# Half of an output projection moved between the last blocks of a banded attention, and sums moved behind a weight split

### Which function is being tuned?

```python
def _swa(x, w_q, sinks, w_o, k_band, v_band, rel_bias):
    ...
    q = (x @ w_q).reshape(B, nb, BLOCK, SWA_KV_HEADS, G, SWA_HEAD_DIM)
    s = jnp.einsum('bnqkgd,bnjkd->bnkgqj', q, k_band).astype(jnp.float32) * SWA_HEAD_DIM ** -0.5
    ...
    s = jnp.where(mask[None, :, None, None], s + bias, -jnp.inf)
    m = jnp.maximum(s.max(-1), sink)
    p = jnp.exp(s - m[..., None])
    denom = p.sum(-1) + jnp.exp(sink - m)
    p = (p / denom[..., None]).astype(x.dtype)
    o = jnp.einsum('bnkgqj,bnjkd->bnqkgd', p, v_band).reshape(B, S, SWA_Q_HEADS * SWA_HEAD_DIM)
    return o @ w_o
...
x = _layernorm(alpha * x + y, ln_mix_g[l], ln_mix_b[l])
```

### What was edited?

In the attention, the features of Y are turned two at a time behind the values of blocks 8, 9 and 12, and the last two behind block 15. The banks C are used for it, so the next block's weights wait until VectorE has made the low parts. The first four features' products of each token tile (`output_part`) go to B0 behind the values of blocks 10, 11 and 13, and half ahead, half behind in block 12; VectorE adds them into X (`output_taken`). The next two features' products (`output_first`) go to A behind blocks 14 and 15 and the end, and the last two features' products follow for all token tiles. The remaining residual add takes X unscaled. In the feed-forward network, the loop of VectorE is unrolled, and each step of the common sums stands behind a split. Two private semaphores are replaced by shared ones.

```diff
--- before.py
+++ after.py
@@ -44,7 +44,7 @@
     ("wo0", 4, 3, 0, 4, 2, 0),
     ("mlp0", 41, 3, 32, 4, 2, 16),
     ("swa", 6, 9, 4, 32, 1, 5),
-    ("ot", 0, 1, 2, 2, 0, 0),
+    ("ot", 0, 0, 0, 0, 0, 0),
     ("wo1", 4, 3, 0, 4, 2, 0),
     ("mlp1", 41, 2, 32, 0, 2, 16),
     ("pre", 0, 1, 0, 4, 0, 0),
@@ -410,6 +410,7 @@
         return st[:, at:at + n]
 
     CONSTS_N, ROWS_N = 11, 9
+    OUT_TURNS, OUT_PARTS, LAST_BLOCK = {8: (0, 1), 9: (2, 3), 12: (4, 5)}, {10: 0, 11: 1, 12: 2, 13: 3}, SWA_KV * T - 1
 
     block = ctx.enter_context(nc.Block())
 
@@ -993,7 +994,7 @@
         tokens(c0 + 2, slot(c0 + 2), XH, XL, 0, KD, 256, ra)
         pe.wait_ge(s_("swa_k"), 1)
 
-        def query_part(p):
+        def query_part(p, ks=range(4)):
 
             g, m, half = 1 + p // 4, p // 2 % 2, p % 2
             c = c0 + 2 + g
@@ -1004,9 +1005,9 @@
                 pe.wait_ge(b_free[0], rb // 2 + 2)
             elif half == 0:
                 pe.wait_ge(s_("swa_q"), p // 2)
-            for k in range(4 * half, 4 * half + 4):
+            for k in (4 * half + x for x in ks):
                 r = mm3(B[0][:], wh[:, k, tok(m)], wl[:, k, tok(m)], XH[:, k, :], XL[:, k, :], k == 0, k == KD - 1)
-            if half:
+            if half and ks[-1] == 3:
                 r.then_inc(chunk_done if m else feat_done, 1)
 
         def block_scores(j):
@@ -1030,6 +1031,8 @@
         def block_weights(j):
             z = j % 2
             pe.wait_ge(s_("swa_p"), j + 1)
+            if j - 1 in OUT_TURNS:
+                pe.wait_ge(s_("ot_lo"), OUT_TURNS[j - 1][1] + 1)
             for kb in range(2):
                 pe.wait_ge(c_free[kb], (n0 + 1 - kb) // 2 + j)
                 todo = [(h, kb) for h in range(4)] if j % T else [(2 * kb, 0), (2 * kb + 1, 0)]
@@ -1056,17 +1059,69 @@
         block_scores(1)
         query_part(0)
         query_part(1)
+        def output_turn(k):
+
+            pe.wait_ge(s_("swa_y"), (8, 8, 12, 16)[k // 2])
+            for t in range(T):
+                r = nc.tensor.transpose(C[k % 2][:, tok(t)], Y[:, t, tok(k)], ident[:])
+            r.then_inc(turned, 1)
+
+        def output_products(bank, t, ks, first, last):
+
+            c = BASE["wo1"][0] + ks[0] // 4
+            pe.wait_ge(lo_ready, c + 1)
+            pe.wait_ge(s_("ot_lo"), ks[-1] + 1)
+            wh, wl = grid(WH[slot(c)], 4, 512), grid(WL[slot(c)], 4, 512)
+            for k in ks:
+                r = mm3(bank[:], YH[:, k, tok(t)], YL[:, k, tok(t)], wh[:, k % 4, :], wl[:, k % 4, :],
+                        first and k == ks[0], last and k == ks[-1])
+            return r
+
+        def output_part(t, ks):
+
+            if ks[0] == 0:
+                pe.wait_ge(*((s_("wo_x"), T + t) if t else (s_("swa_q"), 6)))
+            r = output_products(B[0], t, ks, ks[0] == 0, ks[-1] == 3)
+            if ks[-1] == 3:
+                r.then_inc(chunk_done if t == T - 1 else s_("wo_f"), 1)
+
+        def output_first(t):
+
+            pe.wait_ge(a_free[t], BASE["wo1"][1])
+            output_products(A[t], t, (4, 5), True, False)
+
+        def filling(j, ks):
+
+            if j + 2 < 12:
+                query_part(j + 2, ks)
+            elif j in OUT_PARTS:
+                output_part(OUT_PARTS[j], ks)
+            else:
+                output_first(j - 14)
+
         for j in range(SWA_KV * T):
             block_weights(j)
             if j + 2 < SWA_KV * T:
                 block_scores(j + 2)
-            if j + 2 < 12:
-                query_part(j + 2)
+            if j < 10 or j == 12:
+                filling(j, (0, 1) if j in OUT_TURNS else (0, 1, 2, 3))
             block_values(j)
-        pe.wait_ge(s_("swa_y"), SWA_KV * T)
-        b_all_free(BASE["ot"][2])
-        transposed("ot", Y)
-        tokens_half(BASE["wo1"][0], 0, BASE["wo1"][1], YH, YL, ready_of("ot"))
+            if j in OUT_TURNS:
+                for k in OUT_TURNS[j]:
+                    output_turn(k)
+                filling(j, (2, 3))
+            elif j >= 10:
+                filling(j, (0, 1, 2, 3))
+        pe.wait_ge(s_("wo_x"), 2 * T)
+        output_first(2)
+        output_turn(6)
+        output_turn(7)
+        output_first(3)
+        for k in (6, 7):
+            for t in range(T):
+                r = output_products(A[t], t, (k,), False, k == 7)
+                if k == 7:
+                    r.then_inc(chunk_done if t == T - 1 else tok_done, 1)
         tokens_edge(BASE["wo1"][0] + 2, BASE["wo1"][1] + 1, YH, YL, "ln2", normed("ln2"))
         pre_done = lambda t: (s_("pre_n"), t + 1)
         mlp("mlp1", "ln2", normed("ln2"), "pre", pre_done)
@@ -1335,7 +1390,7 @@
             pe.wait_ge(common_done, 3)
             for kh in range(2):
                 nk = min(4, tiles - 4 * kh)
-                pe.wait_ge(s_("ffn_y"), 4 * kh + nk)
+                pe.wait_ge(mlp_lo, 16 + 4 * kh + nk)
                 tokens(c, slot(c), YH, YL, 4 * kh, nk, 512, ra, kh == 0, kh == 1)
                 c += 1
         pe.wait_ge(lo_ready, c + 1)
@@ -1628,6 +1683,11 @@
                                      accum_out=stat(W_SUM + 4 * z + h))
             nc.scalar.activation(stat(W_ES + 4 * z, 4), stat(W_ES + 4 * z, 4), ACT.Exp).then_inc(s_("swa_p"), 1)
 
+        def output_high(k):
+
+            act.wait_ge(turned, turn("ot", k + 1))
+            copy(YH[:, k, :], C[k % 2][:]).then_inc(turned_hi, 1)
+
         block_exp(0)
         split(c0 + 4)
         query(1, 0).then_inc(s_("swa_q"), 1)
@@ -1637,12 +1697,15 @@
             copy(dst, C[0][:, 0:512 if j % T else 256]).then_inc(c_free[0], 1)
             if j + 1 < SWA_KV * T:
                 block_exp(j + 1)
+            for k in OUT_TURNS.get(j, ()):
+                output_high(k)
             if j % 2 and j + 2 < 12:
                 g, m = 1 + (j + 2) // 4, (j + 2) // 2 % 2
                 query(g, m).then_inc(s_("swa_q"), 1)
             if j in (2, 6, 10):
                 split(c0 + 5 + j // 4)
-        hi_transposed("ot", YH)
+        output_high(6)
+        output_high(7)
         splits(BASE["wo1"][0] + 1, 2)
         norm_edge("ln2", 2, BASE["mlp1"][0])
         mlp("mlp1")
@@ -1986,7 +2049,7 @@
                 split(c + 2, 2, i)
                 for m in range(2):
                     act.wait_ge(b_free[m], use + 2 + i * 2)
-                    copy(YH[:, ds(i * 2 + m, 1), :].rearrange("p a n -> p (a n)"), PROD_T[:, m, :]).then_inc(s_("ffn_hi"), 1)
+                    copy(YH[:, ds(i * 2 + m, 1), :].rearrange("p a n -> p (a n)"), PROD_T[:, m, :]).then_inc(mlp_hi, 1)
             c, f0, use = c + tiles, f0 + tiles, use + tiles
             for j in range(4):
                 split(c + 1)
@@ -2387,7 +2450,7 @@
                 for t in range(T):
                     wait_tok(dve, t, g0 + h, c0 + 2 * h + 1)
                     y, x = (v[:, t, 512 * h:512 * h + 512] for v in (Y, X))
-                    if name == "wo0" and h == 0:
+                    if h == 0:
                         tt(y, x, A[t][:], ALU.add).then_inc(a_free[t], 1)
                     else:
                         stt(y, x, ALPHA, A[t][:], ALU.mult, ALU.add).then_inc(a_free[t], 1)
@@ -2502,6 +2565,17 @@
             inv = stat(W_INV + 4 * z, 4).rearrange("p (e q) -> p e q", e=2).unsqueeze(3).broadcast_to([P, 2, 2, 64])
             tt(y, B[1][:, 0:256].rearrange("p (e q d) -> p e q d", e=2, q=2), inv, ALU.mult).then_inc(s_("swa_y"), 1)
 
+        def output_low(k):
+
+            dve.wait_ge(turned_hi, turn("ot", k + 1))
+            tt(YL[:, k, :], C[k % 2][:], f32(YH[:, k, :]), ALU.subtract).then_inc(s_("ot_lo"), 1)
+
+        def output_taken(t):
+
+            dve.wait_ge(*((chunk_done, BASE["wo1"][0] + 1) if t == T - 1 else (s_("wo_f"), T - 1 + t + 1)))
+            x = X[:, t, 0:512]
+            stt(x, x, ALPHA, B[0][:], ALU.mult, ALU.add).then_inc(s_("wo_x"), 1)
+
         block_max(0)
         block_max(1)
         split(c0 + 4)
@@ -2517,10 +2591,15 @@
                 block_out(j - 1)
             if j + 2 < SWA_KV * T:
                 block_max(j + 2)
+            for k in OUT_TURNS.get(j, ()):
+                output_low(k)
+            if j in OUT_PARTS:
+                output_taken(OUT_PARTS[j])
             if j in (2, 6, 10):
                 split(c0 + 5 + j // 4)
         block_out(SWA_KV * T - 1)
-        lo_transposed("ot", YH, YL)
+        output_low(6)
+        output_low(7)
         residual("wo1", "ln2", 2)
         mlp("mlp1", "ln2", "ln3", 3)
 
@@ -2804,7 +2883,7 @@
                 stt(x, y, stat(RS + t), x, ALU.mult, ALU.add).then_inc(s_("fin_x"), 1)
 
         c, ra, rb, _, g0, f0 = BASE["ffn"]
-        use, done = rb // 2, 0
+        use = rb // 2
 
         def product(p, m):
 
@@ -2831,23 +2910,19 @@
                         pair_low(6 + n, p, x)
             seven(6 + n, "ffn", n, None, ready)
             c, f0, use = c + 15, f0 + 8, use + 8
-        for at in range(3):
-            common_sums("ffn", 7, at)
         for n, tiles in ((2, 6),):
```

(24 more changed lines are left out.)

### What does the profiler show before the change?

How to read it: one execution, slowest core, us unless ns; L and a number is a source line. 1 busy time by engine, 2 the same in 40 slices (tenths; PEclk the granted TensorE clock), 3 DMA queues, 4 the chain that set the end, 5 groups by cost and what they waited for, 6 DMA issues and landing times.

```text
span 2423.6 us, 29409 instructions
## 1 busy us (share of the span) xinstructions
PE 2381.8 (98%) x11532; PEld 1968.1 (81%) x11532; DVE 1379.2 (57%) x2075; ACT 962.7 (40%) x1719; POOL 72.8 (3%) x146
## 2 busy tenths in 40 slices
PE   8999999999999999999999999999999999999998
PEld 8778888888878888878888888888877888888877
DVE  4667876766748787675544223223356535574654
ACT  4434444334535444344444323332245534433322
POOL 3000000000000000000000000100000000000000
PEclk9999999999989999999999999999999999999999
DMA  4123323323112322322222332223321122323231
GB/s 141 55 76 130 127 85 122 122 87 105 63 43 87 121 90 86 122 87 87 79 78 70 104 104 70 87 70 103 93 70 53 53 87 90 102 76 127 76 121 70
DMA packets 177061, 219.19 MB, mean 90 GB/s; under 512 B 9987, under 2 KB 131040, under 8 KB 176816
## 3 DMA queue, kind: packets, MB, share of 16 engines
q1 hardware_dynamic: 173152, 204.82, 26.2%
q0 software_dynamic: 3792, 12.75, 1.7%
HBM read 215.43 MB, written 5.27 MB: 91 GB/s over the span
## 4 chain that ended last, share of the span: by engine, by line
PE 94%; DVE 4%; ACT 1%; issue 1%; DMA 0%; SPq 0%; DVEq 0%; ACTq 0%
PE B L584 43%; PE A L584 41%; PE C L584 6%; DVE ar L2231 0%; DVE WL L2024 0%; PE C L1037 0%; PE C L1259 0%; DMA X<-in_x 0%; PE C L1097 0%; PE C L649 0%; PE C L868 0%; PE A L709 0%; ACT XH L1377 0%; DVE Y L2352 0%; DVE X L2804 0%
## 5 line engine op out<-in xcount | busy, mean ns | idle before, releaser
L2024 DVE TENSOR_TENSOR WL<-RAW,WH 128x1024 fp32r<-128x1024 f32 (+3 forms) x346 | 395.4, 1185 | 398.0 <-ACT WH L1374 397.7
L584 PE MATMUL B<-XH,WH 128*128 128x512 f32 (+1 forms) x1432 | 543.7, 384 | 3.4 <-DVE WL L2024 2.0
L584 PE MATMUL B<-XH,WL 128*128 128x512 f32 (+1 forms) x1432 | 536.0, 378 | 0.0
L584 PE MATMUL B<-XL,WH 128*128 128x512 f32 (+1 forms) x1432 | 520.6, 379 | 2.5 <-DVE XL L2178 2.3
L1374 ACT ACTIVATE WH<-RAW 128x1024 fp32r<-128x1024 f32 (+4 forms) x362 | 353.0, 1026 | 418.3 <-PE A L584 278.5
L584 PEld LDWEIGHTS B<-XH,WH 128*128 128x128 f32 x1432 | 269.8, 188 | 71.4 <-issue 17.0
L584 PEld LDWEIGHTS B<-XH,WL 128*128 128x128 f32 x1432 | 269.7, 188 | 50.7
L584 PEld LDWEIGHTS B<-XL,WH 128*128 128x128 f32 x1432 | 260.3, 189 | 52.5 <-DVE XL L2178 4.1
L584 PE MATMUL A<-WH,XH 128*128 128x512 f32 (+2 forms) x688 | 260.7, 379 | 1.5 <-issue 1.0
L584 PE MATMUL A<-WH,XL 128*128 128x512 f32 (+2 forms) x688 | 259.3, 377 | 0.0
L584 PE MATMUL A<-WL,XH 128*128 128x512 f32 (+2 forms) x688 | 259.2, 377 | 0.0
(11 more groups left out here) (372 smaller groups left out, 2968.6 us busy)
## 6 DMA issues: line engine op xcount, KB each, us to landing
RAW<-in_w_in SPq DMA_DIRECT2D x33, 1024.0 KB, 5.1
RAW<-in_mlp_w_up SPq DMA_DIRECT2D x32, 1024.0 KB, 5.3
RAW<-in_mlp_w_down SPq DMA_DIRECT2D x26, 1024.0 KB, 5.1
RAW<-in_w_in SPq DMA_DIRECT2D x48, 512.0 KB, 4.5
RAW<-in_w_ffn_in SPq DMA_DIRECT2D x22, 1024.0 KB, 5.1
RAW<-in_w_ffn_out SPq DMA_DIRECT2D x8, 1024.0 KB, 5.0
ar<-in_mlp_w_down SPq DMA_DIRECT2D x6, 1024.0 KB, 7.6
RAW<-in_mla_w_o SPq DMA_DIRECT2D x4, 1024.0 KB, 5.0
```

The source lines that it names most:

```text
L584: return nc.tensor.matmul(dst, l, r, start=first, stop=last)
L2024: x = tt(WL[s][:, part], RAW[s][:, part], f32(WH[s][:, part]), ALU.subtract)
```

### What were the times without the change?

| what | value |
|---|---|
| median of three runs | 2425.18 us |
| profiled execution, its time and its span | 2425.43 us, 2423.6 us |
| TensorE busy | 2381.8 us, 98% |
| VectorE busy | 1379.2 us, 57% |
| ScalarE busy | 962.7 us, 40% |
| mean granted clock of TensorE | 0.994 |
| TensorE at full clock, 48 matmuls of 512 columns in the chain | 10.88 us |

### What did the forecast say?

The prediction took the kernel as bound by TensorE (98% busy), so only gaps and slow stretches could be won: 3.3 (attention clock) - 0.5 (edge) + 2.0 (feed-forward) = 4.8 us, so 2420.4 us, range 2414 to 2425.

### Did it help?

About level: a run takes 0.23% less time than it did.

The changed kernel takes 2420.02 us (median; 2415.84 to 2421.78) against 2425.37 us for the kernel before (2421.18 to 2427.57) beside it: 5.35 us less, a ratio of 0.9977 with a 95% interval of 0.997 to 0.9984. The profiled execution took 2420.7 us with a span of 2418.9 us, 4.7 us shorter than the 2423.6 us before. TensorE is busy for 2379.2 us, still 98%; its mean granted clock is 0.996 against 0.994.

What follows compares the result with a forecast made beforehand.

Steps and rivals of the forecast that it cites:

- the chance of 0.70 for a time within 0.3%: Whole kernel: 0.70 for within 0.3% of the kernel before, against 0.24 for faster and 0.06 for slower.
- the feed-forward part: Last feed-forward step: splitting the next weights ahead of the common sums removes TensorE's 2.0 us wait almost whole.
- the attention part: Last attention blocks: clock won by dense products between light block products, 3.3 us, less 0.5 us at the edge.
- TensorE's waits would stay: Last attention blocks: parts behind a block's values do not cover the wait ahead; small ones included, about 7 us again.
- The forecast wait of 2.6 us in block 11: Attention: VectorE waits for block 10's first part, adds it, then does its 2.36 us split; about 2.6 us wait.
- the forecast 1.3 us in blocks 14 and 15: Last attention blocks: TensorE was expected to wait about 1.3 us in each of blocks 14 and 15.
- 7 us and 2.5 us were forecast: Attention clock loss: about 7 us before; some 2.5 us kept because block 11's wait may drop the clock once.
- The 0.5 us at the edge of the first half: Attention: the compressed end of the first half may cost 0.5 us at the edge.
- the 1.2 us allowed for transition and order: Attention: of the 7 us of clock loss to win, 1.2 us was expected lost to transition and order.
- all 96 output products move between the blocks: Attention: no TensorE work is added; 96 output products and 32 transposes only move between blocks.
- The strongest rival: Turned-output chain and late split add 8 us of waits, clock low, feed-forward wins 2 us: 2431 us; slower given 0.06.

Runs made afterwards that it cites:

- the first four variants: Kernel before with only the feed-forward part: 2421.61 us; changed kernel with split before addition: 2414.78, parts ahead of values: 2409.26, last three blocks thin: 2419.19.

### Why was the prediction right, and where a term was off?

The total was right: 2420.4 us forecast (2414 to 2425), 2420.02 us measured, and the chance of 0.70 for a time within 0.3% fell on what came, a ratio of 0.9977 (0.997 to 0.9984). The terms were right in part. One was mis-sized: the feed-forward part, forecast at 2.0 us, measured 3.9 us.

**The main cause of the measured gain is the order of VectorE's work in the last feed-forward network, 3.9 us in the traces; the rest is clock won in the attention, 2.8 us.** With the next weight split ahead of the common sums, TensorE no longer stands for 2.0 us, and it no longer runs at half clock for some 3 us behind that wait. The same stretch of products takes 65.28 us in place of 69.15 us, 3.9 us less. With this part alone the kernel took 2421.61 us against 2425.3 us, a ratio of 0.9982 (0.9973 to 0.999). With the sums put back ahead of the split, in the changed kernel, the stretch took 69.19 us again. That kernel, with the attention part and not this order, took 2421.61 us against 2425.0 us, a ratio of 0.999 (0.9981 to 0.9999). So by the medians the two parts alone are worth 3.7 and 3.4 us, and only the traces put the feed-forward part first: it is 3.9 us in both comparisons, while the attention part is 2.8 us in one trace and 4.4 us in the other.

**This is the term that was mis-sized.** The prediction gave the feed-forward part 2.0 us, the wait and nothing else. It had priced the half clock in the attention, but did not look at the clock behind this wait: 0.76 from 2326 to 2328 us and 0.50 from 2328 to 2330 us. The loss was 3.87 us, nearly twice the wait: 2.0 us of waiting and about 1.9 us of slow work behind it.

**The attention part gave 2.8 us in the trace of the changed kernel; 2.8 us were forecast (3.3 less 0.5 at the edge).** From the weights of block 8 to the next norm it took 87.41 us in place of 90.20 us. That TensorE's waits would stay was right: 6.0 us in five waits, against 6.5 us in five before, and 7.4 against 7.5 us with all the small ones, because a part behind a block's values leaves the wait ahead of them open. The forecast wait of 2.6 us in block 11, from a 2.36 us weight split that VectorE did behind the added part, measured 2.55 us; the forecast 1.3 us in blocks 14 and 15 measured 1.34 and 1.28 us. What was won is the clock: by busy time times the missing clock, work at half clock cost 7.4 us before and 3.4 us after (7 us and 2.5 us were forecast). The 0.5 us at the edge of the first half measured 0.2 us, a single wait for the weight split. Of the 4.0 us of clock and 0.1 us of waits the stretch kept 2.8 us. The missing 1.3 us are near the 1.2 us allowed for transition and order, but no row shows where they went. The prediction let all 96 output products move between the blocks; 54 did, and 42 stand behind the values of block 15, which changed no term of its sum. The strongest rival, waits of 8 us and a clock still low (2431 us), did not come.

**The two parts do not add up in one execution.** By the traces they make 3.9 + 2.8 = 6.7 us, and the spans differ by 2423.6 - 2418.9 = 4.7 us. The profiled execution of the changed kernel had one more drop of the clock, at 1085 us, far from the change, behind a wait of 1.67 us that the kernel before has too (1.66 us, at full clock). The kernel before, and then the changed kernel, each a timeline row and windows:

```profile
1085.77 1.52 PE L584 MATMUL B<-XL,WH 128*128 128x256 f32 x8 [1.66 <-DVE XL L2178]
...
1085.00:1091.00 6.00, 4.91 (x36) 4.33 (x36) 5.79 (x12) 4.31 (x10) 0.00 (x0) 1.00 0.00 0
```

```profile
1083.58 1.53 PE L585 MATMUL B<-XL,WH 128*128 128x256 f32 x8 [1.67 <-DVE XL L2241]
...
1085.00:1086.00 1.00, 1.00 (x7) 1.00 (x6) 1.00 (x4) 0.86 (x1) 0.00 (x0) 0.51 0.00 0
...
1087.00:1088.00 1.00, 1.00 (x6) 1.00 (x6) 1.00 (x2) 0.00 (x0) 0.00 (x0) 0.50 0.00 0
```

About 3 us at half clock cost 1.5 us: the lead over the kernel before is 2.19 us at this wait (1085.77 - 1083.58) and 0.71 us some 9 us later (the same matmuls at 1093.14 and 1092.43 us). That is most of the missing 2.0 us. That the forecast of 4.8 us lay so near the 5.35 us of the medians is therefore partly luck: one term was 1.9 us too small, and in the profiled execution a drop of the clock elsewhere, which no term held, took most of that back.

**The clock loss that is left in the attention hangs on one wait.** With VectorE's weight split put ahead of the addition of the first output part in block 10, the wait of block 11 fell from 2.55 to 0.28 us, the clock stayed at 1.00, and the kernel took 2414.78 us. With the output parts ahead of the values, where they cover the waits, all five waits and the drop were gone, and it took 2409.26 us, 10.8 us under the changed kernel. What stays open is why the second slow stretch, at 682 to 692 us before, is missing after. With the products of the last three blocks taken out from between them it came back in the profiled execution (2425.42 us), but the median of 2419.19 us, with mean clocks as in the changed kernel, says that it mostly did not.

The Trainium skill (TensorE: Matmul & The Clock Gate, section "HAM oscillation — how this bites in real kernels") prices slow time as its length times one half. The pace here agrees: 0.43 us from one dense matmul to the next behind the 2.55 us wait, 0.227 us at full clock.

### What carries over to other kernels?

Put independent products ahead of the instruction that waits, not behind it. The same 48 matmuls behind the values left 6.0 us of waits (2420.02 us), and ahead of them left none (2409.26 us). A wait of TensorE of about 2 us should be priced with the granted clock of the windows behind it, since here a wait of 2.0 us cost 3.9 us in one place, and in another a wait of 2.55 us was followed by an estimated loss of 3.4 us in one trace and about half of that in another. On the helping engine, work that nobody waits for soon (the common sums, an addition to X) belongs behind the split or copy that TensorE needs next.

### What did the runs show of the hardware that was not expected?

Waits of the same length do not always have the same effect. The wait of 1.66 or 1.67 us stands in all seven traces, and only the changed kernel's has a drop behind it, about 3 us at 0.50. The 2.55 us wait in block 11 was followed by a granted clock of 0.51 from 672 to 679 us in the changed kernel, and of 0.76 in the same attention with the sums put back ahead of the split. Something similar is seen in whole executions. The kernel before, in the 22 runs beside the first four variants, mostly took 2423.7 to 2426.9 us at a mean clock of 0.993 to 0.995, but three times 2416.9 to 2417.6 us at 0.998. That is 8 us without any change to the program, more than the whole change brought, so differences of this size need many executions and a trace.

The Trainium skill (TensorE: Matmul & The Clock Gate, section "What's actually happening") says that the number of matmuls at the lower clock at the start of a kernel varies from run to run of the same kernel. These runs show a variation of this kind far from the start, by the rows above, and mean clocks of 0.993 to 0.998 for one and the same program.
